# Five packed loads at the start of a hybrid conv and attention layer: two of them moved from SyncE's to ScalarE's DMA queue

## The chip, the cores and the metric

The kernel runs on the 8 cores of one Trainium2 chip. The metric is the device time in microseconds of the slowest core, as the median over executions; lower is better.

## The reference, cut to what matters

One layer on x of shape (1, 2048, 1024), float32. All of it hangs on one input projection of the normalised x, whose columns hold ten parts:

```python
def reference(x, norm_pre, w_in, conv_w, sinks, w_proj_a, w_proj_b, w_out, norm_post):
    for i in range(DEPTH):
        h = rms_norm(x, norm_pre[i])
        proj = jnp.einsum('bsd,de->bse', h, w_in[i])
        xa, b_gate, c_gate, z_a, q, k, v, z_b, g_a, g_b = jnp.split(proj, SPLIT_POINTS, axis=-1)
        u_a = b_gate * causal_depthwise_conv(c_gate * xa, conv_w[i]) * jax.nn.silu(z_a)
        y_a = jnp.einsum('bsc,cd->bsd', u_a, w_proj_a[i])
        u_b = sliding_window_attention_with_sinks(q, k, v, sinks[i]) * jax.nn.silu(z_b)
        y_b = jnp.einsum('bsc,cd->bsd', u_b, w_proj_b[i])
        merged = jax.nn.sigmoid(g_a) * y_a + jax.nn.sigmoid(g_b) * y_b
        out = jnp.einsum('bsd,de->bse', merged, w_out[i])
        x = x + rms_norm(out, norm_post[i])
    return x
```

The row factor of the first RMSNorm multiplies a whole row, so it can be applied after the projection; the kernel does so.

## The kernel before, in words

Each core takes 256 of the 2048 tokens (T) and the 64 before them (HALO), 320 columns of x transposed (TH). Every product is made of three matmuls of rounded halves: a value is split in a high part (ScalarE, `*_hi`) and a low part (VectorE, `*_lo`, the value minus the high part), and high by high, low by high and high by low are summed (`three`, L364 to L369; all its matmuls stand at L368).

The weights come in pieces of 512 KB ([128, 1024]). Pieces 2 to 89 go through five raw buffers (`w_raw`): SyncE loads (`load`, L337 to L341), ScalarE makes `w_hi` (`split_hi`, L569 to L572), VectorE `w_lo` (`split_lo`, L764 to L767). Piece p is loaded only when the low half of piece p - 5 is done (`wlo_ready`, L340).

The start is different. x transposed (`xt`), the pre-norm factors and the weights of k and v (pieces 0 and 1, `kv_raw`) are packed on the host into five parts, `head[0]` to `head[4]`, with 1, 1, 2, 2 and 2 of the eight k blocks (`HEAD_PARTS`, L52). The first has 292 KB, the second 288 KB, the other three 576 KB each. This text counts them from 1 to 5. They land in the buffer `stage`.

The order of the DMA issues is written out by hand. SyncE issues the five parts (L343, L344), pieces 2 to 4 (L345, L346), the two blocks of x in rows (`x_rows`, L348), the halo's rows (L349), then piece 5 and on. ScalarE issues one small DMA, the constants (`consts`, taps, sinks and the halo mask, L680), ahead of its first activation (L682).

ScalarE then goes through the eight k blocks in order (L683 to L689): it waits for the part, makes `h_hi` of a block (L687), and at the first block of a part the high half of the part's k and v weights (`kv_hi`, L565). VectorE does the same for the low halves (L948 and `kv_lo`, L761), then reads the constants (L953).

TensorE first runs matmuls on the identity matrix (L491), then the jobs of the table `JOBS`. Jobs 0 and 1 (v and k) go side by side, k block by k block with 320 columns, each part as soon as its low halves are there (L381 to L384). Then jobs 2 to 5 (q) go side by side with 258 columns, on pieces 2 to 5. After their sixth k block (`NORM_AFTER`, L402) TensorE spreads the row norms to all partitions (`norm_spread`, L479 and L484). It waits there for the norm path: ScalarE squares the rows of x_rows and the halo (`x_norm`, L621 to L626), VectorE adds eps (L853), GpSimd takes the power -0.5 (L1051). After that the remaining jobs follow one another, and the attention, the merge and the output projection at their places in the table.

Of the kernel before, what the change touches and what calls it, by code (L numbers as in the profile page):

```python
# [51 lines left out]
HEAD_PARTS = [(0, 1), (1, 2), (2, 4), (4, 6), (6, 8)]  # L52
HEAD_AT = [KT + begin * (TH + KV) for begin, _ in HEAD_PARTS] + [KT + KT * (TH + KV)]
HEAD_AT[0] = 0
HEAD_PART = [n for n, (begin, end) in enumerate(HEAD_PARTS) for _ in range(begin, end)]
PIECE_ENDS = [end * KV_PIECES % KT == 0 for _, end in HEAD_PARTS]

ROWS_BEFORE = 5
WARM = 10
CHANNEL_MAJOR = ("q", "zb", "xa", "c", "za", "b")  # L60
# [102 lines left out]
def build_program():  # L163
# [4 lines left out]
    def dram(name, shape, kind="ExternalInput"):  # L168
        return nc.dram_tensor(name, shape, f32, kind=kind).ap()

    head = [dram(f"head{n}", [P, HEAD_AT[n + 1] - HEAD_AT[n]]) for n in range(len(HEAD_PARTS))]
# [9 lines left out]
    def sb(name, shape, dt=f32):  # L181
        return ctx.enter_context(nc.sbuf_tensor(name, shape, dt))

    def sem(name):
        return ctx.enter_context(nc.semaphore(name))
# [19 lines left out]
    stage = sb("stage", [P, HEAD_AT[-1]])  # L205
# [50 lines left out]
    head_loaded = [sem(f"head_loaded{n}") for n in range(len(HEAD_PARTS))]  # L256
# [76 lines left out]
    with ctx, nc.Block() as block:  # L333

        @block.sync
        def _(sp):
            def load(p):  # L337

                if p >= RAW:
                    sp.wait_ge(wlo_ready, p - RAW + 1)  # L340
                sp.dma_start(w_raw[:, p % RAW, :], pieces[p]).then_inc(raw_loaded[p % RAW], 16)  # L341

            for n in range(len(HEAD_PARTS)):  # L343
                sp.dma_start(stage[:, HEAD_AT[n]:HEAD_AT[n + 1]], head[n]).then_inc(head_loaded[n], 16)  # L344
            for p in range(KV_PIECES, ROWS_BEFORE):  # L345
                load(p)  # L346
            for t in range(NT):
                sp.dma_start(x_rows[:, t, :], x_own[t]).then_inc(rows_loaded[t], 16)  # L348
            sp.dma_start(halo_rows, x_halo).then_inc(rows_loaded[NT], 16)  # L349
            for p in range(ROWS_BEFORE, NPIECES):  # L350
                load(p)
                if p == 2 * RING:

                    sp.wait_ge(wlo_ready, KV_PIECES)
                    sp.dma_start(gpost[:, :], norm_post.to_broadcast([P, D])).then_inc(gpost_loaded, 16)
            for n, (t, begin, end) in enumerate(STORED_PARTS):

                sp.wait_ge(res_added, n + 1)
                sp.dma_start(out[t][:, begin:end], x_rows[:, t, begin:end]).then_inc(stored, 16)
            sp.wait_ge(stored, 16 * len(STORED_PARTS))  # L360
# [199 lines left out]
        def _(act):  # L560
# [74 lines left out]
            def act_part(j, kind, tile):  # L635
# [28 lines left out]
                elif kind in ("ga", "gb"):  # L664
# [10 lines left out]
                    if kind == "ga":  # L675
                        act.wait_ge(*drained(j))
                        A.activation(tanh_wide[:, t, :], tanh_wide[:, t, :], ACT.Copy,
                                     scale=x_rstd[:, t:t + 1]).then_inc(tanh_normed, 1)

            act.dma_start(consts[:, :], small).then_inc(consts_loaded, 16)  # L680
            act.wait_ge(pool_set, 2)
            A.activation(half_rstd[:, :], mhalf[:, :], ACT.Copy)  # L682
            for k in range(KT):  # L683
                n = HEAD_PART[k]
# [442 lines left out]
```

## Time and profile before

| what | us |
|---|---|
| median of 3 runs | 290.89 |
| lowest and highest | 289.73, 305.98 |
| the profiled execution's own time | 291.28 |
| its span on the slowest core (core 3) | 289.5 |
| spans of all cores | 285.8 to 289.5 |
| TensorE busy on core 3 | 277.6 (96%) |
| VectorE busy | 194.0 (67%) |
| ScalarE busy | 165.8 (57%) |

The profile is of one execution, on the slowest core unless a row says otherwise. Times are microseconds from the core's first instruction. PE is TensorE (PEld its weight loads), DVE VectorE, ACT ScalarE, POOL GpSimd, SP SyncE; SPq and ACTq are the instructions by which SyncE and ScalarE issue DMAs. PEclk is the clock granted to TensorE as a share of 2.4 GHz. The DMA share is the mean busy share of the core's 16 DMA engines; it can exceed 1, since packets overlap.

### The profile page before, as it was taken

The page shows a single profiled execution, that of the slowest core. Times are in us where ns is not written, and L with a number is a line of the kernel's source. Part 1 is how long each engine was busy: PE and PEld are TensorE (multiplying, and loading weights), DVE is VectorE, ACT ScalarE, POOL GpSimd, SP SyncE. Part 2 cuts the span into 40 slices and gives each one's busy share as a digit, 9 for nine tenths or more (in the row PEclk, how much of TensorE's full clock was granted, in tenths as well). Part 3 has the DMA queues.
Part 4 walks back from the last instruction along what each step waited for, and adds up shares of the span by engine and source line. Part 5 has one row for each costly group of instructions (what it writes and reads, how often), then busy time and mean ns, then how long its engine had stood idle before and what let it go on. Part 6 is the DMA issues. An engine that isn't in the chain of part 4 may idle for free.

```text
span 289.5 us, 5483 instructions; the slowest of 8 cores (285.8 to 289.5 us)
## 1 busy us (share of the span) xinstructions
PE 277.6 (96%) x1866; PEld 258.0 (89%) x1866; DVE 194.0 (67%) x274; ACT 165.8 (57%) x297; POOL 3.1 (1%) x12
## 2 busy tenths in 40 slices
PE   7697999999999999999999999999999999999992
PEld 7687999999999999999999988888888888888891
DVE  2642988869968867878787666594883574479142
ACT  4636967367556628739646779659753615526020
POOL 1001000000000000000000000000000000000000
PEclk9799999999999999999999999999999999999998
DMA  6998679957726652564845442655655538523021
GB/s 172 304 299 307 184 250 186 322 163 204 221 84 208 196 178 87 207 200 102 275 155 147 147 145 74 217 168 185 231 203 162 208 126 305 162 75 144 1 75 72
DMA packets 14651, 51.76 MB, mean 179 GB/s; under 512 B 1760, under 2 KB 1760, under 8 KB 14624
## 3 DMA queue, kind: packets, MB, share of 16 engines
q1 hardware_dynamic: 14480, 51.39, 56.2%
q8 instruction: 16, 0.26, 0.4%
q14 instruction: 11, 0.09, 0.1%
q10 hardware_dynamic: 144, 0.02, 0.0%
HBM read 50.35 MB, written 1.05 MB: 178 GB/s over the span
## 4 chain that ended last, share of the span: by engine, by line
PE 88%; DMA 6%; SPq 2%; ACT 1%; issue 0%; DVE 0%; POOL 0%; DVEq 0%; POOLq 0%; ACTq 0%
PE bank L368 84%; DMA x_rows<-x_own 6%; PE bank L434 1%; PE bank L446 1%; SPq L341 1%; SPq L344 1%; PE bank L471 1%; ACT gates L624 0%; ACT gate_b L624 0%; POOL x_rstd L1051 0%; PE bank L479 0%; DVE x_rows L1033 0%; SPq L348 0%; DVEq L333 0%; POOLq L333 0%
## 5 line engine op out<-in xcount | busy, mean ns | idle before, releaser
L766 DVE TENSOR_TENSOR w_lo<-w_raw,w_hi 128x1024 fp32r<-128x1024 f32 x88 | 105.7, 1220 | 32.4 <-ACT w_hi L572 32.2
L368 PE MATMUL bank<-h_hi,w_hi 128*128 128x258 f32 (+1 forms) x400 | 114.7, 287 | 2.7 <-DVE w_lo L761 2.2
L368 PE MATMUL bank<-h_lo,w_hi 128*128 128x258 f32 (+1 forms) x400 | 113.9, 285 | 0.0
L368 PE MATMUL bank<-h_hi,w_lo 128*128 128x258 f32 (+1 forms) x400 | 113.7, 284 | 0.0
L572 ACT ACTIVATE w_hi<-w_raw 128x1024 fp32r<-128x1024 f32 x88 | 88.6, 1050 | 16.8 <-PE bank L368 8.8
L368 PEld LDWEIGHTS bank<-h_hi,w_hi 128*128 128x128 f32 x400 | 76.0, 190 | 3.1 <-issue 3.1
L368 PEld LDWEIGHTS bank<-h_lo,w_hi 128*128 128x128 f32 x400 | 76.0, 190 | 0.0
L368 PEld LDWEIGHTS bank<-h_hi,w_lo 128*128 128x128 f32 x400 | 76.0, 190 | 0.0
L368 PE MATMUL bank<-w_hi,ua_hi 128*128 128x512 f32 (+1 forms) x72 | 26.7, 371 | 0.0
L368 PE MATMUL bank<-w_hi,ua_lo 128*128 128x512 f32 (+1 forms) x72 | 26.4, 366 | 0.0
L368 PE MATMUL bank<-w_lo,ua_hi 128*128 128x512 f32 (+1 forms) x72 | 26.3, 366 | 0.0
L586 ACT ACTIVATE probs<-probs,negm,q_scale 128x128 f32<-128x128 f32 x32 | 15.4, 484 | 17.3 <-DVE negm L788 17.3
L368 PE MATMUL bank<-w_hi,h_hi 128*128 128x512 f32 x64 | 25.1, 392 | 0.0
L368 PE MATMUL bank<-w_lo,h_hi 128*128 128x512 f32 x64 | 25.0, 390 | 0.0
L368 PE MATMUL bank<-w_hi,h_lo 128*128 128x512 f32 x64 | 25.0, 390 | 0.0
L368 PEld LDWEIGHTS bank<-w_hi,ua_hi 128*128 128x128 f32 x72 | 13.6, 189 | 2.3 <-issue 0.3
L368 PEld LDWEIGHTS bank<-w_hi,ua_lo 128*128 128x128 f32 x72 | 13.6, 189 | 2.3
L368 PEld LDWEIGHTS bank<-w_lo,ua_hi 128*128 128x128 f32 x72 | 13.6, 189 | 2.1
L368 PEld LDWEIGHTS bank<-w_hi,h_lo 128*128 128x128 f32 x64 | 12.0, 188 | 2.5
L368 PEld LDWEIGHTS bank<-w_hi,h_hi 128*128 128x128 f32 x64 | 12.0, 188 | 2.3
L368 PEld LDWEIGHTS bank<-w_lo,h_hi 128*128 128x128 f32 x64 | 12.0, 188 | 2.3
L674 ACT ACTIVATE gates<-bank,half_rstd 128x512 f32<-128x512 f32 x8 | 5.5, 681 | 13.7 <-PE bank L368 13.7
(103 smaller groups left out, 286.6 us busy)
## 6 DMA issues: line engine op xcount, KB each, us to landing
w_raw<-pieces SPq DMA_DIRECT2D x88, 512.0 KB, 4.6
stage<-head SPq DMA_DIRECT2D x3, 576.0 KB, 8.5
x_rows<-x_own SPq DMA_DIRECT2D x2, 512.0 KB, 17.4
out<-x_rows SPq DMA_DIRECT2D x4, 256.0 KB, 2.1
stage<-norm_post SPq DMA_DIRECT2D x1, 512.0 KB, 9.2
stage<-head SPq DMA_DIRECT2D x1, 292.0 KB, 3.2
stage<-head SPq DMA_DIRECT2D x1, 288.0 KB, 3.5
gates<-x_halo SPq DMA_DIRECT2D x1, 256.0 KB, 18.7
```

Of the source, the lines that this page charges most:

```text
L341: sp.dma_start(w_raw[:, p % RAW, :], pieces[p]).then_inc(raw_loaded[p % RAW], 16)
L344: sp.dma_start(stage[:, HEAD_AT[n]:HEAD_AT[n + 1]], head[n]).then_inc(head_loaded[n], 16)
L368: mm = nc.tensor.matmul(dst, s, v, start=first and n == 0, stop=last and n == 2)
L434: mm = nc.tensor.matmul(scores_banks[:, c // 2, c % 2, :, :], queries[:, s % 4, c, :], keys[:, s % GROUPS, :, c * CHUNK:(c + 2) * CHUNK], ...
L446: mm = nc.tensor.transpose(bank[:, TURN_BANK, c * P:(c + 1) * P], probs[:, s % 2, c, :], ident[:, :])
L471: mm = nc.tensor.transpose(bank[:, TURN_BANK + n % 2, k * P:(k + 1) * P], merged[:, t, at:at + P], ident[:, :])
L572: A.activation(w_hi[:, p % RING, :], w_raw[:, p % RAW, :], ACT.Copy).then_inc(whi_ready, 1)
L586: A.activation(probs[:, s % 2, c, :], probs[:, s % 2, c, :], ACT.Exp, bias=negm[:, c:c + 1], scale=q_scale[:, c:c + 1], accum_out=esum[:, ...
L674: A.activation(tanh_wide[:, t, :], job_bank(j), ACT.Tanh, scale=half_rstd[:, t:t + 1]).then_inc(frees(j), 1)
L766: V.tensor_tensor(w_lo[:, p % RING, :], w_raw[:, p % RAW, :], f(w_hi[:, p % RING, :]), ALU.subtract).then_inc(wlo_ready, 1)
```

## The change

Parts 2 and 4 are issued by ScalarE, ahead of the constants; parts 1, 3 and 5 stay with SyncE. Contents, destinations, semaphores and all that consumes them are the same.

```diff
+SP_PARTS, ACT_PARTS = (0, 2, 4), (1, 3)
...
-            for n in range(len(HEAD_PARTS)):
+            for n in SP_PARTS:
                 sp.dma_start(stage[:, HEAD_AT[n]:HEAD_AT[n + 1]], head[n]).then_inc(head_loaded[n], 16)
...
+            for n in ACT_PARTS:
+                act.dma_start(stage[:, HEAD_AT[n]:HEAD_AT[n + 1]], head[n]).then_inc(head_loaded[n], 16)
             act.dma_start(consts[:, :], small).then_inc(consts_loaded, 16)
```

On SyncE, at the start of the program, this stood in a row before (128x584 is part 1, 128x576 part 2, 128x1152 the parts 3 to 5):

```order
L344 DMA stage<-head 128x584
L344 DMA stage<-head 128x576
L344 DMA stage<-head 128x1152 x3
L341 DMA w_raw<-pieces 128x1024 x3
L348 DMA x_rows<-x_own 128x1024 x2
L349 DMA gates<-x_halo 64x1024
```

And this stands there now, one line number further down:

```order
L345 DMA stage<-head 128x584
L345 DMA stage<-head 128x1152 x2
L342 DMA w_raw<-pieces 128x1024 x3
L349 DMA x_rows<-x_own 128x1024 x2
L350 DMA gates<-x_halo 64x1024
```

Part 2 and one of the three big parts are gone; everything behind moved two places forward.

On ScalarE, at the start of its program, this stood before:

```order
L680 DMA consts<-small 128x33
L682 ACTIVATE half_rstd<-mhalf 128x3
L687 ACTIVATE h_hi<-stage 128x320
L565 ACTIVATE w_hi<-stage 128x256
L687 ACTIVATE h_hi<-stage 128x320
```

And this now:

```order
L682 DMA stage<-head 128x576
L682 DMA stage<-head 128x1152
L683 DMA consts<-small 128x33
L685 ACTIVATE half_rstd<-mhalf 128x3
L690 ACTIVATE h_hi<-stage 128x320
L566 ACTIVATE w_hi<-stage 128x256
L690 ACTIVATE h_hi<-stage 128x320
```

Two DMA issues stand ahead of the constants' and of the first activation; the order of the activations is the same.

## Rows read from the trace of the kernel before

**Rows 1.** The page's first line, and a line of the cores view.

```profile
span 289.5 us, 5483 instructions; the slowest of 8 cores (285.8 to 289.5 us)
...
core 4: 287.4 us, clock 0.991
```

**Rows 2.** Timeline, TensorE, core 3: start, duration, instruction, [idle before, releaser].

```profile
10.81 0.60 PE L368 MATMUL bank<-h_hi,w_hi 128*128 128x320 f32 x1 [2.18 <-DVE w_lo L761]
...
17.59 0.28 PE L368 MATMUL bank<-h_hi,w_hi 128*128 128x258 f32 x1
...
28.67 0.85 PE L479 MATMUL bank<-ident,x_rstd 128*128 128x128 f32 x6 [1.56 <-POOL x_rstd L1051]
```

**Rows 3.** Timeline, TensorE, core 4.

```profile
11.31 0.39 PE L368 MATMUL bank<-h_hi,w_hi 128*128 128x320 f32 x1 [2.23 <-DVE w_lo L761]
...
18.20 0.28 PE L368 MATMUL bank<-h_hi,w_hi 128*128 128x258 f32 x1
...
26.77 0.78 PE L479 MATMUL bank<-ident,x_rstd 128*128 128x128 f32 x6
```

**Rows 4.** The chain that ended last, core 3: start, duration, what.

```profile
6.50 18.47 DMA x_rows<-x_own
```

**Rows 5.** Timeline, TensorE, core 0.

```profile
10.91 0.38 PE L368 MATMUL bank<-h_hi,w_hi 128*128 128x320 f32 x1 [2.62 <-DVE w_lo L761]
...
16.54 0.28 PE L368 MATMUL bank<-h_hi,w_hi 128*128 128x258 f32 x1
```

**Rows 6.** Windows, core 3: stretch, length, busy times, PEclk, DMA share, GB/s.

```profile
7.00:14.00 7.00, 4.82 (x23) 4.59 (x22) 4.00 (x8) 4.41 (x9) 0.00 (x0) 0.76 1.02 304
...
21.00:28.00 7.00, 5.95 (x48) 5.78 (x48) 1.42 (x3) 4.32 (x8) 0.34 (x1) 1.00 0.95 338
```

**Rows 7.** Windows, core 0, the same columns.

```profile
7.00:14.00 7.00, 4.32 (x28) 3.85 (x27) 4.19 (x8) 4.59 (x10) 0.00 (x0) 1.00 0.95 306
```

**Rows 8.** Timeline, SyncE, core 3.

```profile
1.06 2.27 SPq L344 DMA_DIRECT2D stage<-head  x5
```

**Rows 9.** Timeline, ScalarE, core 3, the start.

```profile
1.06 0.40 ACTq L680 DMA_DIRECT2D consts<-small  x1
...
2.85 0.20 ACT L682 ACTIVATE half_rstd<-mhalf 128x3 f32<-128x3 f32 x1
```

**Rows 10.** DMA issues, core 3, issued 1.06, 1.06, 1.51, 1.97, 2.43, 2.91: us to landing.

```profile
stage<-head SPq DMA_DIRECT2D x1, 292.0 KB, 3.2
consts<-small ACTq DMA_DIRECT2D x1, 16.5 KB, 3.4
...
stage<-head SPq DMA_DIRECT2D x1, 288.0 KB, 3.5
...
stage<-head SPq DMA_DIRECT2D x1, 576.0 KB, 6.6
...
stage<-head SPq DMA_DIRECT2D x1, 576.0 KB, 8.5
...
stage<-head SPq DMA_DIRECT2D x1, 576.0 KB, 9.7
```

**Rows 11.** Timeline, VectorE, core 3: the first use of the constants.

```profile
14.92 0.17 DVE L953 TENSOR_SCALAR nsink<-consts 128x8 f32<-128x8 f32 x1
```

**Rows 12.** DMA queues, core 3, from 2.0 to 3.0 us: q1 SyncE's, q10 ScalarE's.

```profile
q1 hardware_dynamic: 66, 0.15, 62.4%
q10 hardware_dynamic: 35, 0.00, 2.9%
```

**Rows 13.** Timeline, ScalarE, core 3: the first activations of parts 3 and 4.

```profile
8.69 0.56 ACT L687 ACTIVATE h_hi<-stage 128x320 fp32r<-128x320 f32 x1 [2.67 <-DMA stage<-head]
...
11.01 0.56 ACT L687 ACTIVATE h_hi<-stage 128x320 fp32r<-128x320 f32 x1 [0.79 <-DMA stage<-head]
```

**Rows 14.** Timeline, ScalarE, core 4: the same two.

```profile
9.19 0.56 ACT L687 ACTIVATE h_hi<-stage 128x320 fp32r<-128x320 f32 x1 [2.15 <-DMA stage<-head]
...
11.32 0.56 ACT L687 ACTIVATE h_hi<-stage 128x320 fp32r<-128x320 f32 x1 [0.60 <-DMA stage<-head]
```

## The prediction

> **What bounds the kernel now.** I read the spans of the cores first, then the chain that ended last, then the start of TensorE, ScalarE and the DMA issues in time order. The cores' spans lie between 285.8 and 289.5 us, and the slowest, core 3, sets the time [rows 1]. The execution took 291.28 us, so 1.83 us lie around the span of 289.5; the median of the runs shown is 290.89 us, 0.4 us under it. The sum below is made against 291.28.
>
> From the spread of the row norms (L479, jobs 2 to 5 after the sixth k) to the end, TensorE hardly waits, and the remainder is the same length on every core. On core 3 L479 starts at 28.67 us [rows 2] and the span ends at 289.5: 260.8 us. On core 4 it starts at 26.77 [rows 3] of 287.4: 260.7 us. So the time is (latest start of L479 on any core) + 260.7 + 1.83. Everything that the change can do is in the first 28 us, and shows as a shift of that start.
>
> Two things end at L479. One is the norm path: on core 3 the second block of x_rows lands at 6.50 + 18.47 = 24.97 [rows 4], then ScalarE squares it and the halo, VectorE and GpSimd finish, and TensorE, which had waited 1.56 us, goes on at 28.67 [rows 2]. The other is TensorE's own work: on core 4 no wait stands before L479 [rows 3]. There the start is set by when TensorE resumed after the third packed part: at 11.31, after 2.23 us idle [rows 3], and from there it ran through. Five of the eight cores are of this second kind, their L479 row bare of a wait of its own; core 3 is a core whose x_rows came late.
>
> The length of that stretch depends on the clock. From the resumption to the first matmul with 258 columns, which is 36 matmuls (parts 3 to 5: six k of two jobs of three), core 3 needs 17.59 - 10.81 = 6.78 us [rows 2] and core 4 18.20 - 11.31 = 6.89 [rows 3]; core 0 needs 16.54 - 10.91 = 5.63 [rows 5]. In 7 to 14 us core 3 was granted 0.76 on average, so part of the stretch ran at 1.2 GHz, and core 0 was granted 1.00, 2.4 GHz throughout [rows 6, 7]. A fall costs about 1.2 us here. From the 258-column matmuls to L479 core 4 takes another 26.77 - 18.20 = 8.57 us [rows 3]. So L479 = resumption + 6.9 + 8.6 = resumption + 15.5 us with a fall, + 14.2 without.
>
> **The change: what is removed.** SyncE issues three parts in place of five. The five take 2.27 us, 0.45 each [rows 8], so all SyncE's later issues move 0.9 us forward, x_rows among them. That is worth something only if the DMA engines wait for issues. On core 3 their busy share in 7 to 14 us is 1.02 and in 21 to 28 us 0.95 [rows 6]: the bytes in front of x_rows set its landing, not the issue, and these bytes are the same. Bounds for the gain: 0 (engines full) and 0.9 us (all of the issue time). I take 0. SyncE's load of piece 5 waits for the third part's low split (VectorE, end of the first kv piece) and will be issued about 2.4 us later than before; it stands in its queue behind x_rows, which land at 25 [rows 4], so it has over 10 us of cover. Without that cover it would cost the same 2.4 us at piece 5.
>
> **What is added on ScalarE.** Two more DMA issues stand ahead of the constants. The one that stands there takes 0.40 us [rows 9], so the table load and the small activation behind them end 0.8 us later: 2.85 + 0.20 + 0.80 = 3.85 us [rows 9]. The first part lands at 1.06 + 3.2 = 4.3 [rows 10]. 0.4 us of cover, cost nothing; uncovered it would be 0.8 us at the first part. The constants now follow 864 KB in ScalarE's queue and land near 11 us instead of 4.5. VectorE reads them at 14.92 [rows 11], behind the eighth h_lo, which itself moves later. Cost nothing; if they came after that, the first weight piece's split would wait behind them.
>
> **What is moved: who shares with whom.** This is the term that decides. Before, the parts were served one after the other. Their landings on core 3 are issue plus time: 1.06 + 3.2 = 4.3; 1.51 + 3.5 = 5.0; 1.97 + 6.6 = 8.6; 2.43 + 8.5 = 10.9; 2.91 + 9.7 = 12.6 [rows 10]. Now two queues hold parts at once: part 1 (292 KB) with part 2 (288 KB), then part 3 with part 4 (576 KB each), issued nearly together. How the DMA engines share shows at the constants, issued at the same moment as part 1 on the other queue. In 2 to 3 us 66 packets of SyncE's queue and 35 of ScalarE's were served [rows 12]. One part is 128 rows over 16 engines, 8 an engine; if an engine finished its 8 rows first, SyncE's 128 would stand ahead of nearly all of the 35. So they alternate by the row or so.
>
> With equal shares both of a pair finish when the pair is done, at the old landing of the second. Part 1: 5.0 instead of 4.3 (0.7 later). Part 2: 5.0 as before. Part 3: 10.9 instead of 8.6 (2.3 later). Part 4: 10.9 as before. Part 5: 12.6 as before. The consumers take the parts in order, so nobody gains from part 4, and part 3 is the one that TensorE waits for.
>
> The Trainium skill (DMA: Bandwidth & Descriptors, Queues, rings and completion order) says that an engine switches between queue rows only after a whole packet, typically 9 to 17 descriptors. By that rule an engine's 8 rows of one part would go through undivided, the parts would be served 1, 2, 3, 4, 5 as before, and the term would be 0, not 2.3; the packet counts of the first microsecond [rows 12] speak against it here. The same page (Issuing engines are not separate DMA queues) says that issuing from several engines only saves the sequencer's issue time; the busy share of 1.02 [rows 6] agrees, and by it the gain would be at most the 0.9 us above.
>
> **The step from landing to TensorE.** ScalarE starts on part 3 at 8.69 and TensorE resumes at 10.81: 2.12 us [rows 13, 2]. On core 4: 9.19 and 11.31, again 2.12 [rows 14, 3]. ScalarE started on part 4 at 11.01 on core 3 and 11.32 on core 4 [rows 13, 14]; that becomes the start on part 3. TensorE resumes at 13.13 on core 3 (+2.3) and 13.44 on core 4 (+2.1). The idle stretch before it grows from 2.2 to about 3.8 us, since the work on parts 1 and 2 also starts 0.7 later. With a longer pause I expect the clock to fall on all cores, not four of eight; the cores that had it at 2.4 GHz then lose 1.2 us more. After that TensorE is fed: parts 4 and 5 are there, each costs ScalarE 1.7 us, and the 12 matmuls of a part take 3.2 us at the lower clock.
>
> **The sum.** Core 4: 13.44 + 15.5 = 28.9. Core 3: own work 13.13 + 15.5 = 28.6, norm path unchanged at 28.67, so the delay on this core vanishes in the 1.56 us wait and the short waits for pieces before it. Core 0: with core 4's 2.1 us the resumption moves from 10.91 [rows 5] to 13.0, and L479 to 28.5 if the clock falls there. The latest is 28.9 instead of 28.67: +0.2 us on this execution, 291.28 + 0.2 = 291.5. In an execution in which no core's x_rows are late, before would have ended on core 4 at 26.77 + 262.5 = 289.3, and after at 28.9 + 262.5 = 291.4. So single cores lose about 2 us and the slowest core of a run 0 to 2. The latest of eight scatters upward by some tenths; I forecast 291.8 us.
>
> **Rivals.** (A) The above: pairs share, part 3 late. 291.8, own range 290.8 to 292.8. For it: the packet counts; chance 0.60.
> (B) Slightly faster or equal: the engines take a whole part of one queue before the other's, or the rates in the first 5 us rise with two queues. Part 3 lands as before or 0.4 earlier, and SyncE's loads 0.9 earlier. On core 3 L479 at 28.67 - 0.9 = 27.8, then 290.4; with nothing gained 291.3, less in a run without a late core. 290.4; chance 0.22. Against it: full engines and rows 12.
> (C) Slower: the clock falls for longer. The 36 matmuls behind the resumption take 3.2 us per 12 at 1.2 GHz, thus 9.6 in place of 6.9: +2.7 us on core 4, L479 at 31.6, 294.2 us. It decides from the point where the fall lasts over more than the 12 matmuls that it covers now. For it: a pause nearly twice as long. Against: TensorE is busy from the resumption on, and on core 3 it had its clock back within 3.1 us. Chance 0.15.
> (D) The clock does not return before L479, or the ordering of the later loads breaks: 72 more matmuls at double length, + 8.6 us, 300 us. Nothing in the trace does that. 0.03.
>
> **The numbers.** Likeliest 291.8. The range takes in B down to 289.7 (B in a run with no late core) and C up to 294.2. About 2% of 291, 5.8 us, is what a measurement of this kernel can tell from no change. A, B and C are all inside it; beyond on the slow side only D and part of C's tail (0.04), on the fast side almost nothing, as all of the start-up that the change touches is worth 0.9 us (0.01).
>
> **What would show it.** Right: part 3's landing near 10.9 beside part 4's, ScalarE's start on part 3 near 11.0, TensorE resuming near 13.1 on most cores, part 5 unchanged, x_rows unchanged within a few tenths, L479 without a wait on most cores, near 28.5. Wrong: part 3 landing near 8.6 and 4 near 10.9 (then B), x_rows landing 0.9 us earlier, or a granted clock of 0.5 beyond 17 us (then C). The constants landing after 15 us would show the cover on ScalarE's queue was misread.

## The result, and the profile after

The changed kernel takes 292.05 us (median of 5 executions, 291.84 to 292.79), the kernel before 289.95 us (5 executions). The ratio is 1.0077, with a 95% interval of 1.0048 to 1.0107: slower by 2.2 us, less than the 2% that counts as a difference. The forecast was 291.8 us. Executions in which cores of one die were slowed at a lower clock, such as one of the five before (305.98 us), are left out of the ratios, which is why e8 below, with one undisturbed execution, has none.

The profiled execution is the one of 292.05 us. The page's first line, and lines of the cores view:

```profile
span 290.1 us, 5483 instructions; the slowest of 8 cores (286.5 to 290.1 us)
```

```profile
core 0: 287.4 us, clock 0.989
...
core 3: 290.1 us, clock 0.995
core 4: 290.1 us, clock 0.996
...
core 6: 289.9 us, clock 0.996
core 7: 286.5 us, clock 0.995
```

The page is core 4's now, and core 4 was the example of a core bound by its own work [rows 3], so the two can be laid side by side. The chain that ended last on it, in order of time (start, duration, what):

```profile
1.51 9.59 DMA stage<-head
11.18 0.57 ACT h_hi L690
11.85 0.47 DVE h_lo L951
12.37 0.70 DVE w_lo L764
13.31 16.26 PE bank L369 x108
29.57 0.61 PE bank L480 x6
```

Before, the chain of the slowest core began with x_rows, 18.47 us long [rows 4]. Now it begins with part 3, issued at 1.51 and landed at 11.1, and from 13.31 to the norm spread it is TensorE without a wait. TensorE's timeline on core 4 (start, duration, instruction, and in brackets the idle time before it and who ended it):

```profile
8.78 0.61 PE L369 MATMUL bank<-h_hi,w_hi 128*128 128x320 f32 x1 [2.19 <-DVE w_lo L764]
9.18 0.47 PE L369 MATMUL bank<-h_lo,w_hi 128*128 128x320 f32 x1
9.45 0.47 PE L369 MATMUL bank<-h_hi,w_lo 128*128 128x320 f32 x1
...
13.31 0.61 PE L369 MATMUL bank<-h_hi,w_hi 128*128 128x320 f32 x1 [0.99 <-DVE w_lo L764]
13.71 0.47 PE L369 MATMUL bank<-h_lo,w_hi 128*128 128x320 f32 x1
...
20.84 0.28 PE L369 MATMUL bank<-h_hi,w_hi 128*128 128x258 f32 x1
```

```profile
29.41 0.78 PE L480 MATMUL bank<-ident,x_rstd 128*128 128x128 f32 x6
```

TensorE resumes after part 3 at 13.31 instead of 11.31 [rows 3]: 2.00 us. The 36 matmuls up to the ones with 258 columns take 20.84 - 13.31 = 7.53 us instead of 6.89: 0.64. The rest to the row-norm spread (L480, which was L479) is 8.57 as before. Together 26.77 + 2.00 + 0.64 = 29.41, the row's number, and 29.41 + 260.7 gives the span of 290.1. On this core the whole loss is in the first 21 us.

TensorE's clock has to be read with care here. The matmuls of 320 columns start 0.27 us apart. On core 0 of the same execution such a spacing goes with a granted clock of 0.50, that is 1.2 GHz (timeline, then the window with PEclk, DMA share and GB/s at its end):

```profile
12.26 0.47 PE L369 MATMUL bank<-h_hi,w_hi 128*128 128x320 f32 x1
12.52 0.47 PE L369 MATMUL bank<-h_lo,w_hi 128*128 128x320 f32 x1
```

```profile
12.00:13.00 1.00, 1.00 (x5) 1.00 (x5) 1.00 (x3) 1.00 (x3) 0.00 (x0) 0.50 0.91 255
16.00:17.00 1.00, 1.00 (x9) 1.00 (x8) 0.10 (x1) 0.99 (x1) 0.00 (x0) 1.00 1.00 348
```

On core 4 the windows say 1.00 for the same spacing:

```profile
9.00:12.00 3.00, 3.00 (x12) 2.91 (x12) 0.47 (x2) 0.82 (x2) 0.00 (x0) 1.00 0.96 275
```

12 matmuls in 3 us at a granted 1.00 cannot be, when core 0 had 9 in 1 us at 1.00 later on. I take the spacing as the true record. A matmul with this spacing has a row of 0.47 us, and is called slow from here on: core 4 has 27 among its 48 matmuls with 320 columns, core 3 has 24 and core 6 has 26. Before, core 4 had 11 and no core more than 15.

On these three cores the clock did not fall in the pause ahead of part 1. It had not risen yet. The last warm-up instructions (two a matmul) on core 4 in this run, and on core 4 in the run with 16 warm-up matmuls (e3 below):

```profile
4.67 1.92 PE L492 MATMUL bank<-ident 128*128 128x128 f32 x8
```

```profile
4.66 2.55 PE L492 MATMUL bank<-ident 128*128 128x128 f32 x20
```

That is 0.24 us an instruction against 0.13. So the warm-up of the changed kernel ended on core 4 at 6.59 us with the clock still low, TensorE then stood idle for 2.19 us, and its matmuls went on 0.27 us apart until 18.1 us (with the pause ahead of part 3 between them). On core 0 the warm-up was as slow, but part 1 was there at once, and its matmuls came 0.15 us apart from 8.0 us on.

How the engines shared is in the DMA queues of core 4 (packets, MB, busy share), from 6 to 8 us and from 8 to 10 us, q1 being SyncE's and q10 ScalarE's:

```profile
q1 hardware_dynamic: 70, 0.30, 51.7%
q10 hardware_dynamic: 66, 0.27, 49.2%
```

```profile
q10 hardware_dynamic: 74, 0.28, 53.5%
q1 hardware_dynamic: 75, 0.29, 52.5%
```

The two queues had equal shares. The landings on core 4 fit that (KB, us from issue; issued at 1.06, 1.06, 1.5, 1.5 and near 2):

```profile
stage<-head SPq DMA_DIRECT2D x1, 292.0 KB, 5.8
stage<-head ACTq DMA_DIRECT2D x1, 288.0 KB, 6.1
...
stage<-head SPq DMA_DIRECT2D x1, 576.0 KB, 9.6
stage<-head ACTq DMA_DIRECT2D x1, 576.0 KB, 9.9
...
stage<-head SPq DMA_DIRECT2D x1, 576.0 KB, 11.4
consts<-small ACTq DMA_DIRECT2D x1, 16.5 KB, 11.5
```

Each pair lands together: 6.9 and 7.1, then 11.1 and 11.4. Part 5 lands at 13.4, the constants at 13.5.

### The profile page after: what moved, and what is told of

It is laid out like the page before. It is cut to its first block, busy times and chain, and to the rows that moved or that the text cites. A ratio compares the mean times of both kernels' runs of the same rounds, so it can differ in the third digit from the quotient of the medians.

```text
span 290.1 us, 5483 instructions; the slowest of 8 cores (286.5 to 290.1 us)
## 1 busy us (share of the span) xinstructions
PE 279.0 (96%) x1866; PEld 259.4 (89%) x1866; DVE 193.8 (67%) x274; ACT 165.7 (57%) x297; POOL 3.1 (1%) x12
## 3 DMA queue, kind: packets, MB, share of 16 engines
HBM read 50.35 MB, written 1.05 MB: 177 GB/s over the span
## 4 chain that ended last, share of the span: by engine, by line
PE 93%; DMA 3%; DVE 1%; ACT 0%; issue 0%; DVEq 0%; POOLq 0%; SPq 0%; ACTq 0%
PE bank L369 90%; DMA stage<-head 3%; PE bank L435 1%; PE bank L447 1%; PE bank L472 1%; DVE x_rows L1036 0%; DVE w_lo L764 0%; DVEq L334 0%; PE bank L480 0%; POOLq L334 0%; ACT h_hi L690 0%; DVE h_lo L951 0%; PE bank L419 0%; PE bank L485 0%; SPq L345 0%
## 5 line engine op out<-in xcount | busy, mean ns | idle before, releaser
L587 ACT ACTIVATE probs<-probs,negm,q_scale 128x128 f32<-128x128 f32 x32 | 15.4, 483 | 17.3 <-DVE negm L791 17.3
L369 PEld LDWEIGHTS bank<-w_hi,ua_hi 128*128 128x128 f32 x72 | 13.6, 189 | 2.4 <-issue 0.3
L369 PEld LDWEIGHTS bank<-w_hi,ua_lo 128*128 128x128 f32 x72 | 13.6, 189 | 2.2
L369 PEld LDWEIGHTS bank<-w_lo,ua_hi 128*128 128x128 f32 x72 | 13.6, 189 | 2.1
L675 ACT ACTIVATE gates<-bank,half_rstd 128x512 f32<-128x512 f32 x8 | 5.5, 682 | 13.7 <-PE bank L369 13.7
## 6 DMA issues: line engine op xcount, KB each, us to landing
stage<-head ACTq DMA_DIRECT2D x1, 576.0 KB, 10.4
```

What stands on the lines that cost most here:

```text
L369: mm = nc.tensor.matmul(dst, s, v, start=first and n == 0, stop=last and n == 2)
L587: A.activation(probs[:, s % 2, c, :], probs[:, s % 2, c, :], ACT.Exp, bias=negm[:, c:c + 1], scale=q_scale[:, c:c + 1], accum_out=esum[:, ...
L675: A.activation(tanh_wide[:, t, :], job_bank(j), ACT.Tanh, scale=half_rstd[:, t:t + 1]).then_inc(frees(j), 1)
```

## The experiments

Each is told as its edit, what was expected, and what came. Ratios are to runs of the kernel before on the same chip. The theory throughout: two queues with work get equal shares of the DMA engines, so a part lands near the part that shares with it, TensorE gets the part it waits for late, and what follows runs partly at the lower clock. A core on which part 1 (where part 1 is alone in the queues, part 2) comes 0.6 to 2.8 us later than on its neighbour is called a late core.

**e1, part 2 alone on ScalarE's queue.**

```diff
-SP_PARTS, ACT_PARTS = (0, 2, 4), (1, 3)
+SP_PARTS, ACT_PARTS = (0, 2, 3, 4), (1,)
```

> Only part 2 is issued by ScalarE; parts 1, 3, 4 and 5 stay on SyncE. Theory (a pair of parts shares the DMA engines row by row, and both land when the pair is done): part 1 lands with part 2 (5.0 us on most cores, near 7 on cores where part 2 is late), part 3 at its old place near 8.6 to 9.1, since no part 4 shares with it; TensorE resumes after it near 10.8 to 11.3 and the row-norm spread starts by 27.5 us. Time within 0.3% of the kernel before, 290.0 to 290.8 us. Rival (any part on the second queue costs the full price, through ScalarE's issue time or a slower start of the DMAs): as the changed kernel, near 292 us, with resumption near 13.

Measured: 1.0015 (0.9989 to 1.0042). The profiled execution has part 1 late on four cores, as in the changed kernel, and the time hardly moves. Core 3, ScalarE's first activations of parts 1 and 3, then TensorE:

```profile
7.62 0.56 ACT L690 ACTIVATE h_hi<-stage 128x320 fp32r<-128x320 f32 x1 [4.07 <-DMA stage<-head]
9.60 0.57 ACT L690 ACTIVATE h_hi<-stage 128x320 fp32r<-128x320 f32 x1 [0.35 <-DMA stage<-head]
```

```profile
9.43 0.38 PE L369 MATMUL bank<-h_hi,w_hi 128*128 128x320 f32 x1 [2.85 <-DVE w_lo L764]
```

```profile
26.96 0.78 PE L480 MATMUL bank<-ident,x_rstd 128*128 128x128 f32 x6
```

TensorE starts part 1 at 9.43 and has no pause left ahead of part 3. The spread starts at 26.96, where the changed kernel has 29.3 on such a core. So neither the late part 1 nor the use of ScalarE's queue is the loss; the rival falls. Part 3 was expected at its old place, and that held on the other four cores only (started at 8.3 to 8.6 us); on the late ones it started at 9.4 to 10.4.

**e2, part 4 alone on ScalarE's queue.**

```diff
-SP_PARTS, ACT_PARTS = (0, 2, 4), (1, 3)
+SP_PARTS, ACT_PARTS = (0, 1, 2, 4), (3,)
```

> Only part 4 is issued by ScalarE. Theory: it shares from the first microsecond with parts 1 and 2 and lands near 8.6 us; part 3 is behind all of it and lands near 10.9, so TensorE resumes near 13.1; part 1 lands 0.7 to 2.5 us later than before and part 2 up to 3.5 later. Row-norm spread at 28.5 to 29.4, time 291.5 to 292.5 us, 0.5 to 0.9% over the kernel before. Rival (the loss of the changed kernel is made by part 1 waiting for part 2 alone): part 3 does not matter, time within 0.3% of the kernel before.

Measured: 1.0076 (1.0050 to 1.0102), the ratio of the changed kernel and within the 0.5 to 0.9% expected; the median of 292.96 is over the range in us, as the kernel before took 290.71 on this chip. Part 3 is started between 10.6 and 12.7 us, on core 2 at 12.68, and TensorE resumes there at 14.80 (first row ScalarE, second TensorE):

```profile
12.68 0.56 ACT L690 ACTIVATE h_hi<-stage 128x320 fp32r<-128x320 f32 x1 [1.88 <-DMA stage<-head]
```

```profile
14.80 0.61 PE L369 MATMUL bank<-h_hi,w_hi 128*128 128x320 f32 x1 [1.13 <-DVE w_lo L764]
```

Moving part 4 alone makes the full loss, moving part 2 alone none that can be measured. Of the two moved issues it is the fourth part's that costs. e2 by itself would leave a doubt, since parts 1 and 2 are started as late as 8.2 and 10.5 us in it, against 4.6 and 7.0 at the latest before; e1 removes it, as it differs from the changed kernel in part 4's queue only.

**e3, the changed kernel with 16 warm-up matmuls.**

```diff
-WARM = 10
+WARM = 16
```

> The changed kernel with 16 warm-up matmuls on the identity in place of 10 (they are then at work until about 9.4 us and not 6.6). Theory (half of the loss is the clock: TensorE is idle ahead of part 1 on four cores, and then runs 30 to 36 of the first 48 matmuls at 1.2 GHz): the matmuls of 320 columns start 0.15 us after one another throughout, resumption stays near 13.1 to 13.6, the row-norm spread comes 1.5 to 2 us earlier than in the changed kernel, near 27.5; time 290.0 to 290.7 us. Rival (the landing of part 3 alone sets the loss): unchanged, 291.8 to 292.3 us.

Measured: 1.0045 (1.0018 to 1.0071), median 291.78. The profiled execution (290.43 us) does what the theory said on its four late cores, of which core 4 is one:

```profile
8.88 0.38 PE L369 MATMUL bank<-h_hi,w_hi 128*128 128x320 f32 x1 [1.67 <-DVE w_lo L764]
...
13.51 0.39 PE L369 MATMUL bank<-h_hi,w_hi 128*128 128x320 f32 x1 [2.63 <-DVE w_lo L764]
18.87 0.28 PE L369 MATMUL bank<-h_hi,w_hi 128*128 128x258 f32 x1
```

The resumption is as late as in the changed kernel (13.51), but the 36 matmuls take 5.36 us instead of 7.53, and the spread starts at 27.44. It was the lowest of the 12 executions though, and the median is 1.4 us over it. Cores 0, 3 and 6 still had 11 or 12 slow matmuls in it. So with the clock up before the pause a late core gains about 2 us, and over runs the warm-up gives back perhaps 0.3% of 0.8%; the two intervals overlap, and the share is not settled more finely. The expected 290.0 to 290.7 was missed, and the median stands at the edge of the rival's range.

**e4 and e12, the kernel before with 14 warm-up matmuls.**

```diff
-WARM = 10
+WARM = 14
```

> The kernel before with 14 warm-up matmuls (until about 8.4 us). Theory (the clock fall behind the pause ahead of part 3 costs 1.2 us on about half of the cores): the two first parts' matmuls run 8.4 to 10.8 us, the pause ahead of part 3 goes, no core falls to 1.2 GHz, the row-norm spread starts near 25.5 where x_rows are not late; time 288.4 to 289.4 us. Rival (x_rows or the weight pieces hold the spread anyway): no change from the kernel before, with a wait of 1 us or more ahead of the spread on most cores.

Measured: 0.9966 (0.9936 to 0.9997), median 289.81, 0.4 us over the range expected. It was repeated:

> The kernel before with 14 warm-up matmuls once more. If its gain of 0.34% was real, the interval excludes 1 again, at 0.996 to 0.998. Rival (x_rows and the last parts leave no room, as with six parts): 0.999 to 1.001.

Measured: 1.0000 (0.9984 to 1.0015), so the gain did not come back. Seven of eight cores had no slow matmul in this run, and five waited for the norm path ahead of the spread: the rival, that x_rows hold it, is what the profile shows. A faster clock in the start of the kernel before has little to give.

**e5, parts 2 to 5 on ScalarE's queue.**

```diff
-SP_PARTS, ACT_PARTS = (0, 2, 4), (1, 3)
+SP_PARTS, ACT_PARTS = (0,), (1, 2, 3, 4)
```

> A larger dose: part 1 on SyncE, parts 2 to 5 on ScalarE. Theory (the two queues alternate row by row, so every part shares with whatever SyncE issued behind): part 3 and the parts after it share with the weight pieces 2 to 4 and then with x_rows. Part 3 lands near 10.5 to 11.5 us, part 4 near 14 to 15, part 5 near 17 to 19, the pieces 2 to 4 earlier than before; TensorE waits ahead of parts 4 and 5 as well, row-norm spread near 31 to 33, time 294 to 297 us, 1.2 to 2% over the kernel before. Rival (the queue that a part is issued on only changes the issue time): within 0.5% of the kernel before.

Measured: 1.0140 (1.0084 to 1.0196), median 294.55. Core 4, ScalarE's first activations of parts 3, 4 and 5, then TensorE:

```profile
9.83 0.56 ACT L690 ACTIVATE h_hi<-stage 128x320 fp32r<-128x320 f32 x1 [3.01 <-DMA stage<-head]
...
13.88 0.56 ACT L690 ACTIVATE h_hi<-stage 128x320 fp32r<-128x320 f32 x1 [2.51 <-DMA stage<-head]
...
17.90 0.56 ACT L690 ACTIVATE h_hi<-stage 128x320 fp32r<-128x320 f32 x1 [2.48 <-DMA stage<-head]
```

```profile
32.37 0.78 PE L480 MATMUL bank<-ident,x_rstd 128*128 128x128 f32 x6
```

Parts 4 us apart where they had been 1.7 to 2.4 apart [rows 10]: half of the engines' service goes to SyncE's queue (141 packets against 146 of ScalarE's from 8 to 12 us), where the weight pieces and x_rows stand that nobody needs yet. The larger dose makes the larger loss, as expected.

**e6, the queues swapped.**

```diff
-SP_PARTS, ACT_PARTS = (0, 2, 4), (1, 3)
+SP_PARTS, ACT_PARTS = (1, 3), (0, 2, 4)
```

> The queues are swapped: parts 1, 3 and 5 on ScalarE, 2 and 4 on SyncE. Theory (equal shares, neither queue is preferred): as the changed kernel within its scatter, 291.5 to 292.7 us; part 5 shares with the weight pieces now and lands 1 to 2 us later, with TensorE busy meanwhile. Rival (SyncE's or ScalarE's queue is served first): parts 1 and 3 land back near 4.3 and 8.6 us or beyond 12, and the time moves by over 1 us from the changed kernel's.

Measured: 1.0103 (1.0072 to 1.0135), median 293.01, 0.3 us over the range expected; the interval overlaps the changed kernel's. Part 3 is started at 9.9 to 12.9 us, on no core back near 8.6 and on one only beyond 12, so neither queue is served first. Part 5 is started at 13.7 to 16.4, since it shares with the weight pieces.

**e7, part 4 on ScalarE's queue, issued when part 1 has landed.**

```diff
-SP_PARTS, ACT_PARTS = (0, 2, 4), (1, 3)
+SP_PARTS, ACT_PARTS = (0, 1, 2, 4), (3,)
...
-            for n in ACT_PARTS:
-                act.dma_start(stage[:, HEAD_AT[n]:HEAD_AT[n + 1]], head[n]).then_inc(head_loaded[n], 16)
             act.dma_start(consts[:, :], small).then_inc(consts_loaded, 16)
             act.wait_ge(pool_set, 2)
             A.activation(half_rstd[:, :], mhalf[:, :], ACT.Copy)
+            act.wait_ge(head_loaded[0], 16)
+            for n in ACT_PARTS:
+                act.dma_start(stage[:, HEAD_AT[n]:HEAD_AT[n + 1]], head[n]).then_inc(head_loaded[n], 16)
```

> Only part 4 is on ScalarE, and is issued only when part 1 has landed, near 4.4 us; parts 1 and 2 have the DMA engines to themselves as in the kernel before. Theory (the delay of part 3 by the part that shares with it is what costs): part 1 starts at 4.4 and part 2 at 5.2 to 7 as before, part 3 lands later, near 9.5 to 10.5, TensorE resumes near 12, row-norm spread near 27.5 to 28.3, time 291.0 to 292.0 us. Rival (the loss comes from the late part 1): time of the kernel before, 290.7 us or less.

Measured: 1.0146 (1.0096 to 1.0195), median 294.28, 2.3 us over the range expected, and for a reason that I had not thought of. Part 3 was not delayed: ScalarE starts it at 8.2 to 9.3 us on all cores, as in the kernel before. Part 4 was, until 14.3 to 15.4. Core 3, the issue, then the DMA queues from 4 to 6, 6 to 8, 8 to 10 and 10 to 12 us:

```profile
4.29 0.34 ACTq L686 DMA_DIRECT2D stage<-head  x1
```

```profile
q1 hardware_dynamic: 101, 0.30, 100.9%
...
q1 hardware_dynamic: 148, 0.59, 101.2%
...
q1 hardware_dynamic: 120, 0.48, 73.3%
q10 hardware_dynamic: 27, 0.12, 20.9%
...
q10 hardware_dynamic: 67, 0.31, 50.7%
q1 hardware_dynamic: 71, 0.27, 43.5%
```

ScalarE's queue was not served at all for 4 us after the issue, then at equal shares; on the other seven cores too part 4 was issued by 4.8 us and had no packet before 8.5. So the experiment did not delay the part it was made to delay, and its loss has another source than the changed kernel's, where part 4 came no later than before. It shows that a loss arises with parts 1 to 3 in time, if TensorE stands in front of part 4. It does not test the rival, that the late part 1 makes the changed kernel's loss; e1 does.

**e8, the kernel before with 18 warm-up matmuls.**

```diff
-WARM = 10
+WARM = 18
```

> The kernel before with 18 warm-up matmuls (until about 10.3 us). If the gain of 14 warm-up matmuls comes from fewer falls of the clock, it stays or grows by a few tenths in that, but the matmuls of parts 1 and 2 now run 10.3 to 12.7 us, 1 to 1.5 us past the readiness of part 3, which comes back as a later row-norm spread (26.5 to 27): time 289.7 to 290.7 us, no better than with 14. Rival (the longer the warm-up the better, as x_rows bound the spread): 289.0 us or less.

One execution counts, of 290.11 us, which is within the range expected and also what the kernel before takes. Inconclusive.

**e9 and e10, the third part cut in two, and that with 14 warm-up matmuls.**

```diff
-HEAD_PARTS = [(0, 1), (1, 2), (2, 4), (4, 6), (6, 8)]
+HEAD_PARTS = [(0, 1), (1, 2), (2, 3), (3, 4), (4, 6), (6, 8)]
```

> The kernel before with the third part cut in two: six parts of 1, 1, 1, 1, 2 and 2 k blocks, all on SyncE, in order. It is the opposite of the change: the block that TensorE waits for comes sooner. Theory (an earlier third part shortens the pause, and the pause makes the clock fall): the third part lands near 6.8 to 7.5 us, TensorE takes it near 9 to 9.5, the fourth near 10.8 to 11.3; fewer cores run at 1.2 GHz, row-norm spread near 25.5 to 26.5 where x_rows are not late; time 289.2 to 290.2 us, 0.1 to 0.5% under the kernel before. Rival (only the sum of the bytes counts, and the last parts set TensorE's pace): no change beyond 0.1%.

Measured: 0.9986 (0.9965 to 1.0008), median 289.75.

> Six parts as above and 14 warm-up matmuls. Theory: both work on the same pause, so the gains do not add; no core falls to 1.2 GHz, row-norm spread near 25.3 to 26.3; time 288.9 to 289.8 us, at most 0.2% under the kernel with 14 warm-up matmuls alone. Rival (they act on different pauses): 288.5 us or less.

Measured: 1.0000 (0.9983 to 1.0018), median 289.99. In e9 the third block came at 7.5 to 8.5 us and the clock hardly fell (4 slow matmuls at most on a core), as expected, but the spread starts at 25.6 to 26.6, on four cores after a wait for the norm path. An earlier third part has no return that can be measured, and the changed kernel's loss is not mirrored by a gain on the other side. e10 missed its range by 0.2 us, and on cores 6 and 7 the clock did fall (12 and 10 slow matmuls).

**e11, the changed kernel once more.**

> The changed kernel once more, on the chip and beside the runs of the next kernel. Theory and rival agree on 0.5 to 1.0% over the kernel before; what is looked for is whether the cores on which part 1 comes near 7 us vary from run to run, and whether on them TensorE starts its matmuls of 320 columns at 1.2 GHz: theory, 20 or more matmuls 0.27 us apart on two to five cores, row-norm spread on them near 29.

Measured: 1.0078 (1.0050 to 1.0106), median 292.08, the first result again. Part 1 is started at 6.7 to 7.7 us on cores 1, 3, 5 and 7; in the first profile it was 7.0 to 7.4 on cores 1, 3, 4 and 6. Two of these (1 and 7) have 28 and 23 slow matmuls and start the spread at 29.5; the other two have 10 and 8 and start it at 27.3 and 28.0. All four are late cores. On cores 1 and 7 the last eight warm-up instructions took 1.92 and 1.91 us, the clock still low; on cores 3 and 5 they took 1.57 and 1.48, so it rose before the pause there. In both profiles of the changed kernel the slowest cores are late cores whose clock had not risen when the warm-up ended.

No version beat the kernel before.

## Why the prediction was right or wrong, point by point

- **The time is the latest row-norm spread plus a fixed remainder.** Right: 29.41 + 260.7 = 290.1 on core 4.
- **The slowest core loses 0 to 2 us.** The forecast of the time came out 0.25 us low, that of the loss much too low: 291.8 is 0.5 us over the profiled execution before and 0.9 over the median of three, 290.89, that it was made beside, and 2.2 us were measured. The profiled execution before, of 291.28 us, had a core whose x_rows came late, which hides the new wait; the median of the five is 289.95. For an execution without a late core of that kind the prediction had 289.3 before and 291.4 after, and that is close to what came. So the time fits, while the loss that the forecast stood for was less than half of the measured one.
- **SyncE's earlier issues are worth nothing.** Right. On core 4 SyncE issues x_rows at 4.79 us instead of 6.46 (core 3: 4.86 instead of 5.72), and ScalarE starts on the second block at 22.26 us; before it was at 22.04.
- **ScalarE's two issues cost nothing.** Right in the cost. They take 0.90 us, and the small activation ends at 4.03 us, which is before part 1 lands (4.7 at the earliest). The constants were mis-sized: landed at 13.5 us on core 4, predicted near 11; VectorE reads them at 16.49.
- **Equal shares, so that both of a pair land together.** The shares are right, 66 to 70 and 74 to 75 packets on the two queues of core 4, and 58 to 59 from 6 to 8 us on core 0. The landing together is not: on core 0 part 3 still lands 1.6 us ahead of part 4, on the four late cores 0.3 to 0.5. The Trainium skill's rule of whole packets, typically of 9 to 17 descriptors (DMA: Bandwidth & Descriptors, Queues, rings and completion order) would have kept the order of the parts; the pairs that land within 0.3 us of each other on core 4 are against it in this case.
- **Part 1 0.7 us later.** The term that was mis-sized. On cores 0, 2, 5 and 7 ScalarE starts it at 4.8 to 5.1, as forecast. On the other four it starts at 7.0 to 7.4, since the part that shares with it is late there; in the kernel before only part 2 was late on such cores (started at 6.2 to 7.0 on four cores) and part 1 was spared. e1 shows that this alone costs nothing that can be measured.
- **Part 3 2.3 us later, at the old landing of part 4.** Right on the four cores that set the time: started at 11.0 to 11.5, TensorE resuming at 13.1 to 13.6, forecast 13.1 and 13.4. On the others it is too large: started at 9.2 to 10.0, only 0.4 to 1.0 us after its old place, with part 4 landing 0.4 to 1.6 us behind it. e1 and e2 show that this term is the one that costs. Its size on the late cores is in part luck. By the mean start of part 3 over four cores, one profile each, they stood at 8.85 us before, 9.77 in e1 and 11.19 in the changed kernel, so the move of part 4 made 1.4 us and that of part 2 the other 0.9, which the prediction did not have. The other four stood at 8.93, 8.44 and 9.65.
- **One pause of 3.8 us and a fall of the clock on all cores.** Wrong in form. On the four late cores there are two pauses, 2.2 to 2.7 us and 0.8 to 1.6 us. On three of them the clock did not fall in a pause at all, it had not risen since the start; on core 1 it was up and came down at 10.5 us. The stretch of 36 matmuls takes 7.1 to 7.5 us there instead of 6.9. Of the other four, cores 0 and 2 are slow behind one pause of 2.1 and 2.5 us, and cores 5 and 7 are not behind pauses of 3.12 and 2.91 us (5.35 us for the 36 matmuls).
- **The spread at 28.9 on the latest core.** Measured 29.41: + 0.6 from the clock, - 0.1 from the resumption.
- **The rivals.** B (slightly faster or equal) is excluded by the interval. Of C, a longer stretch at the lower clock, a part came true, though by a late rise and not by a long fall: 27 slow matmuls on core 4. As the clock rose near 18.1 us, it cost 0.6 and not 2.7 us.

The late cores are what the prediction lacked. In 13 of the 14 profiles of this case, the kernel before's among them, exactly one core of each pair 0 and 1, 2 and 3, 4 and 5, 6 and 7 is late, though not always the same one (in e9's, cores 4 and 5 are only 0.3 us apart). Five of them:

| profile | late cores |
|---|---|
| before | 1, 2, 4, 6 |
| changed | 1, 3, 4, 6 |
| changed again (e11) | 1, 3, 5, 7 |
| e1 | 0, 3, 4, 7 |
| e2 | 0, 2, 5, 6 |

From 2 to 6 us the DMA engines of a late core of the changed kernel moved 0.70 to 0.82 MB, those of the others 1.05 to 1.14, and each pair together 1.79 to 1.90; before, a pair moved 1.68 to 1.80, less unevenly split. This looks like two cores that share a supply, but no run here takes one of a pair away. What they share, and what picks the late one, stays open.

## What to carry to other kernels

When DMA engines are full, as they were here, the order of the issues on one queue works as a priority list, and a second queue takes it away: it gives half of the service to whatever stands in it. Put on a second queue only what is needed no later than the head of the first, and compare sums of bytes ahead of each needed transfer instead of issue times. And ask which of a stage's arrivals an engine really stands in front of: moving part 2 alone cost nothing measurable, moving part 4 cost about 2 us, although part 4 itself did not come later. And a warm-up is worth what it reaches: where it ended before the clock had risen, the wait behind it was followed by slow matmuls up to 18 us.

## What the runs showed of the hardware that I had not expected

- A DMA issued on an idle queue while the engines were busy with another queue's work (e7, issued at 4.29 us) had no packet served from 4 to 8 us, against about 1 us from the first issue (1.06 us) to the first packets (between 2 and 3 us) at the start of the program. After that the shares were equal. In this run a second queue did not get past the backlog of the first; why is open.
- The granted clock that the windows show can be wrong ahead of the first rise: 1.00 on core 4 from 9 to 12 us with matmuls 0.27 us apart, a spacing that goes with 0.50 elsewhere. The spacing of matmuls of one shape is the surer sign.
- Pauses of 2.9 and 3.1 us of TensorE left the clock at 2.4 GHz on two cores (5.35 us for the 36 matmuls), while on core 0 a pause of 2.13 us was followed by a fall (6.89 us). The length of the pause alone does not tell.
- In 13 of 14 profiles exactly one core of each pair of neighbours (0 and 1, 2 and 3, and so on) got its first parts 0.6 to 2.8 us later than the other, with one queue in use or two.
